# Building the routing tables of a mixture-of-experts layer in four stages of 2, 2, 6 and 6 experts instead of three of 2, 7 and 7

### What is the reference?

```
def moe(x, w_router, router_bias, w_gate, w_up, w_down):
    b, s, d = x.shape
    xt = x.reshape(-1, d)
    scores = jax.nn.sigmoid((xt @ w_router).astype(jnp.float32))
    sel = scores + router_bias.astype(jnp.float32)
    epg = N_EXPERTS // N_GROUPS
    grp = lax.top_k(sel.reshape(-1, N_GROUPS, epg), TOP_K)[0].sum(-1)
    g_idx = jnp.argmax(grp, axis=-1)
    in_grp = (jnp.arange(N_EXPERTS) // epg)[None, :] == g_idx[:, None]
    _, e_idx = lax.top_k(jnp.where(in_grp, sel, NEG), TOP_K)
    w = jnp.take_along_axis(scores, e_idx, axis=-1)
    w = w / w.sum(-1, keepdims=True)
    gates = (jax.nn.one_hot(e_idx, N_EXPERTS, dtype=jnp.float32) * w[..., None]).sum(1).astype(x.dtype)
    y = jnp.zeros_like(xt)
    for e in range(N_EXPERTS):
        hid = jax.nn.silu(xt @ w_gate[e]) * (xt @ w_up[e])
        y = y + gates[:, e:e + 1] * (hid @ w_down[e])
    return y.reshape(b, s, d)
```

### What was edited?

The tables are built in four stages of 2, 2, 6 and 6 experts. The second stage, with index steps of its own, is done in expert 0 ahead of `rows_low(0)`. The third stage stands in expert 0's list on VectorE after `hidden_low(0)` and has its small matmuls and index steps in expert 1; the fourth is built in expert 1, with its index steps after it. The two large tables get another place in the buffer, 6 KB that the first high half of expert 0's up weights used. The first low half of expert 1's gate weights stands ahead of `hidden(0)`. GpSimd waits for the third and fourth lists ahead of the gathers of experts 4 and 10.

```diff
--- before.py
+++ after.py
@@ -208,6 +208,7 @@
         hidT = at(52, DE).rearrange("p (k n) -> p k n", k=KE)
         picks = at(0, 4096).bitcast(BF16).rearrange("p (t e n) -> p t e n", t=NT, e=NE)
         over_w = at(0, 4096)
+        late_picks = at(63, NT * 6 * P // 2).bitcast(BF16).rearrange("p (t e n) -> p t e n", t=NT, e=6)
         HALF = CH // 2
         even_hi = x_hi.rearrange("p k n -> p (k n)")
         odd_hi = one_pass_at("odd_hi", arena_base, CH)
@@ -312,8 +313,8 @@
 
         PER_LAYER = {
             "mo_mm": 8, "mo_read": 8, "ln_ve": NT, "ln_std": NT, "ln_done": NT, "xf_mm": 8, "xf_cp": 8, "lnp_in": 32,
-            "xs_st": 16 * NT, "lnp2_in": 32, "logit_mm": NT, "score": 1, "mask": 1, "pos_mm": 1, "picks": 3,
-            "idx_mm": 3, "idx": 2, "nover": 1, "g_full0": 128, "g_full1": 128, "s_done0": 128, "s_done1": 128,
+            "xs_st": 16 * NT, "lnp2_in": 32, "logit_mm": NT, "score": 1, "mask": 1, "pos_mm": 1, "picks": 4,
+            "idx_mm": 4, "idx": 4, "nover": 1, "g_full0": 128, "g_full1": 128, "s_done0": 128, "s_done1": 128,
             "xt_mm": 32, "xt_hi": 32, "xt_lo": 32, "w_mm": 96, "e_hi": 96, "e_lo": 96, "silu": 16, "hid": 16, "ht_mm": 16,
             "ht_cp": 16, "ht_lo": 16, "y_cp": 32, "y_in0": 32, "y_in1": 32, "y_in2": 32, "y_in3": 32,
             "x_scaled": NT, "y_all": 1, "ln2_rs": NT, "ln2_z": NT, "ln2_ve": NT,
@@ -512,6 +513,11 @@
 
             return L[l]["w_mm"], L[l].value("w_mm", 2 * (p + 1))
 
+        def picks_of(stage):
+
+            e0, e1 = STAGES[stage]
+            return picks[:, :, e0:e1, :] if stage < 2 else late_picks
+
         def load(sp, c, src, kk=KD):
             if c >= SLOTS:
                 sp.wait_ge(*reader_done(c - SLOTS))
@@ -519,7 +525,7 @@
 
         NROW = -(-(NB0 + 2) * RELW // 512)
 
-        STAGES = [(0, 2), (2, 9), (9, NE)]
+        STAGES = [(0, 2), (2, 4), (4, 10), (10, NE)]
         ROUNDS = 6
 
         block = ctx.enter_context(nc.Block())
@@ -792,11 +798,13 @@
 
                 mt = meta.rearrange("p (t e c) -> p t e c", t=NT, e=NE)
                 m.wait(pe, "picks", stage + 1)
-                if stage == 1:
-                    m.wait(pe, "idx", 1)
-                for e in range(*STAGES[stage]):
+                if stage >= 1:
+                    m.wait(pe, "idx", stage)
+                e0, e1 = STAGES[stage]
+                for e in range(e0, e1):
                     for t in range(NT):
-                        ins = mm(ps[7][:, 4 * e:4 * e + 4], picks[:, t, e, :], mt[:, t, e, :], t == 0, t == NT - 1)
+                        ins = mm(ps[7][:, 4 * e:4 * e + 4], picks_of(stage)[:, t, e - e0, :], mt[:, t, e, :],
+                                 t == 0, t == NT - 1)
                 ins.then_inc(m["idx_mm"], 1)
 
             def experts(l):
@@ -851,15 +859,16 @@
                                 ins = mm(ps[5 + half][:, :], hidT_lo[:, k, :], w_hi[:, k - 2 * h, n], False, k == KE - 1)
                         ins.then_inc(m["w_mm"], 1)
 
+                slot_tokens(m, 1)
                 rows_T(0)
                 gate_up(0)
-                slot_tokens(m, 1)
-                slot_tokens(m, 2)
                 rows_T(1)
                 hidden_T(0)
                 gate_up(1)
+                slot_tokens(m, 2)
                 rows_T(2)
                 down(0)
+                slot_tokens(m, 3)
                 hidden_T(1)
                 with pe.Fori(0, ROUNDS) as i:
                     for e in (2, 3):
@@ -1123,7 +1132,7 @@
                     if h == 0:
                         filled(act, base + p, i)
                     if p == 3:
-                        m.wait(act, "idx_mm", len(STAGES))
+                        m.wait(act, "idx_mm", 2)
                     elif p >= 2:
                         m.wait(act, "w_mm", 2 * (p - 2) + h + 1, i, 12)
                     copy(hi_half(p, h), slot(base + p, 1)[:, 0, HALF * h:HALF * (h + 1)]).then_inc(m["e_hi"], 1)
@@ -1452,14 +1461,18 @@
 
                 e0, e1 = STAGES[stage]
                 shape = [P, NT, e1 - e0, P]
-                tt(picks[:, :, e0:e1, :], slot_bf[:, :].unsqueeze(1).unsqueeze(1).broadcast_to(shape),
+                if stage == 2:
+                    L[l].wait(dve, "w_mm", 3)
+                elif stage == 3:
+                    L[l].wait(dve, "idx_mm", 3)
+                tt(picks_of(stage), slot_bf[:, :].unsqueeze(1).unsqueeze(1).broadcast_to(shape),
                    t3(pos_bf, NE)[:, :, e0:e1].unsqueeze(3).broadcast_to(shape), ALU.is_equal).then_inc(L[l]["picks"], 1)
 
-            def rows_from_slots(l, part):
-
-                e0, e1 = STAGES[0] if part == 0 else (STAGES[0][1], NE)
+            def rows_from_slots(l, stage):
+
+                e0, e1 = STAGES[stage]
                 slots_to_rows(link, L[l], "idx_mm", "idx", ps[7][:, 4 * e0:4 * e1], idx_f[:, 4 * e0:4 * e1], e1 - e0,
-                              idxg[:, e0:e1], idxs[:, e0:e1], idx_a[:, e0:e1], count=1 if part == 0 else len(STAGES))
+                              idxg[:, e0:e1], idxs[:, e0:e1], idx_a[:, e0:e1], count=stage + 1)
 
             def rest_of_routing(l):
                 m = L[l]
@@ -1523,6 +1536,9 @@
 
                     for h in range(2):
                         weight_low(down_at(e - 1), h, i)
+                    if e == 1:
+                        rows_from_slots(l, 2)
+                        slots(l, 3)
                     weight_low(gate_at(e + 1), 0, i)
                     hidden(e, i)
                     weight_low(gate_at(e + 1), 1, i)
@@ -1534,20 +1550,21 @@
                 for h in range(2):
                     weight_low(gate_at(0), h)
                 slots(l, 1)
+                rows_from_slots(l, 1)
                 rows_low(0)
                 for h in range(2):
                     weight_low(up_at(0), h)
-                slots(l, 2)
                 rest_of_routing(l)
+                weight_low(gate_at(1), 0)
                 hidden(0)
-                for h in range(2):
-                    weight_low(gate_at(1), h)
-                rows_from_slots(l, 1)
+                weight_low(gate_at(1), 1)
                 rows_low(1)
                 hidden_low(0)
+                slots(l, 2)
                 for h in range(2):
                     weight_low(up_at(1), h)
                 expert(1)
+                rows_from_slots(l, 3)
                 with dve.Fori(0, ROUNDS) as i:
                     for e in (2, 3):
                         expert(e, i)
@@ -1805,6 +1822,10 @@
                 gather(3)
                 for e in range(NE):
                     scatter(e)
+                    if e + 4 == STAGES[2][0]:
+                        m.wait(pool, "idx", 3)
+                    elif e + 4 == STAGES[3][0]:
+                        m.wait(pool, "idx", 4)
                     if e + 4 < NE:
                         gather(e + 4)
```

### What did one profiled run look like?

The page is one execution under the profiler, slowest core; times in us unless marked ns, Lnnn a source line. Parts: engine busy times, 40 slices in busy tenths (PEclk is TensorE's granted clock), DMA queues, the critical chain, the costliest instruction groups (busy, mean ns, idle before and its releaser), DMA issues.

```text
span 1319.6 us, 13557 instructions
## 1 busy us (share of the span) xinstructions
PE 1160.8 (88%) x4933; PEld 841.1 (64%) x4933; DVE 914.0 (69%) x1088; ACT 638.2 (48%) x731; POOL 193.0 (15%) x134
## 2 busy tenths in 40 slices
PE   7999999999489999999618999969958999999950
PEld 6789866545378888888514444424547888888840
DVE  5222054634789889999464899963488998899937
ACT  4321055500568878887333111130156788788831
POOL 3000000000112222111163000000111222221004
PEclk9999999999589999999858999969958999999985
DMA  9763330114179999999941030300417999999823
GB/s 273 227 214 128 128 128 1 42 71 160 62 269 374 376 375 385 380 392 370 358 164 33 0 128 0 128 0 16 177 55 264 388 367 389 384 380 389 311 80 142
DMA packets 60160, 280.66 MB, mean 213 GB/s; under 512 B 8592, under 2 KB 11328, under 8 KB 51747
## 3 DMA queue, kind: packets, MB, share of 16 engines
q1 hardware_dynamic: 42864, 234.89, 47.3%
q0 software_dynamic: 13696, 31.32, 7.0%
q10 hardware_dynamic: 3556, 13.87, 3.1%
HBM read 273.52 MB, written 28.02 MB: 229 GB/s over the span
## 4 chain that ended last, share of the span: by engine, by line
PE 76%; DVE 17%; DMA 3%; ACT 2%; issue 1%; SPq 0%; ACTq 0%; POOLq 0%; DVEq 0%
PE ps L602 70%; DVE arena L1704 8%; PE ps L813 2%; PE ps L705 2%; DMA arena<-Y 1%; PE ps L834 1%; DVE x_tok L1652 1%; DMA Y<-arena 1%; DMA arena<-xs,arena 1%; DVE mv L1644 1%; DVE ring_part L1507 1%; DVE x_tok L1655 1%; DMA arena<-in_x_dram 1%; PE ps L611 1%; DVE stats L1365 0%
## 5 line engine op out<-in xcount | busy, mean ns | idle before, releaser
L1507 DVE TENSOR_TENSOR ring_part<-ring,x_hi 128x2048 fp32r<-128x2048 f32 x96 | 219.5, 2290 | 28.2 <-ACT x_hi L986 27.0
L1507 DVE TENSOR_TENSOR ring_part<-ring,odd_hi 128x2048 fp32r<-128x2048 f32 x92 | 210.3, 2290 | 23.5 <-ACT odd_hi L986 22.4
L986 ACT ACTIVATE x_hi<-ring 128x2048 fp32r<-128x2048 f32 x96 | 184.0, 1921 | 60.3 <-PE ps L602 60.3
L602 PE MATMUL ps<-ring_part,xgT_hi 128*128 128x512 f32 x512 | 202.5, 396 | 0.0
L986 ACT ACTIVATE odd_hi<-ring 128x2048 fp32r<-128x2048 f32 x92 | 176.6, 1922 | 50.3 <-PE ps L602 50.3
L1704 DVE SCALAR_TENSOR_TENSOR arena<-arena 128x512 f32<-128x512 f32 x181 | 121.1, 744 | 0.0
L602 PE MATMUL ps<-x_hi,xgT_hi 128*128 128x512 f32 x256 | 105.2, 411 | 12.4 <-DVE xgT_lo L1500 12.4
L602 PE MATMUL ps<-x_feat,ring 128*128 128x512 f32 x256 | 112.9, 600 | 0.3 <-issue 0.3
L602 PEld LDWEIGHTS ps<-ring_part,xgT_hi 128*128 128x128 f32 x512 | 98.5, 192 | 19.8
L602 PE MATMUL ps<-x_hi,xgT_lo 128*128 128x512 f32 x256 | 102.7, 401 | 0.0
L602 PE MATMUL ps<-ring_part,hidT_hi 128*128 128x512 f32 x256 | 99.9, 390 | 0.0
(11 more groups left out here) (210 smaller groups left out, 1899.0 us busy)
## 6 DMA issues: line engine op xcount, KB each, us to landing
ring<-in_w_gate_dram SPq DMA_DIRECT2D x32, 2048.0 KB, 12.3
ring<-in_w_up_dram SPq DMA_DIRECT2D x32, 2048.0 KB, 12.2
ring<-in_w_down_dram SPq DMA_DIRECT2D x32, 2048.0 KB, 13.0
ring<-in_w_pw_dram SPq DMA_DIRECT2D x6, 2048.0 KB, 15.8
ring<-in_w_in_attn_dram SPq DMA_DIRECT2D x5, 2048.0 KB, 10.7
arena<-Y ACTq DMA_DIRECT2D x16, 512.0 KB, 8.1
bias_rep<-bias_one ACTq DMA_DIRECT2D x1, 4608.0 KB, 17.8
ring<-in_w_out_attn_dram SPq DMA_DIRECT2D x2, 2048.0 KB, 10.9
```

Of the source, the lines that this page charges most:

```text
L602: return pe.matmul(out_, lhsT, rhs, start=first, stop=last)
L986: return act.activation(out_, in_, ACT.Copy)
L1507: tt(slot_part(base + p, 1)[:, 0, n], slot(base + p, 1)[:, 0, n], hi_half(p, h).bitcast(F32), ALU.subtract).then_inc(m["e_lo"], 1)
```

### What were the times without the change?

| what | value |
|---|---|
| median of 3 runs | 1320.1 us (1319.81 to 1321.66) |
| profiled execution | 1322.03 us, span 1319.6 us |
| TensorE (PE) busy | 1160.8 us, 88% |
| VectorE (DVE) busy | 914.0 us, 69% |
| ScalarE (ACT) busy | 638.2 us, 48% |
| GpSimd (POOL) busy | 193.0 us, 15% |
| mean granted TensorE clock | 0.926 of full |

### Faster or slower?

About level: a run takes 0.42% more time than it did.

| | before | after |
|---|---|---|
| median of 7 runs | 1319.81 us (1315.68 to 1321.66) | 1326.11 us (1322.43 to 1327.77) |
| profiled execution | 1322.03 us, span 1319.6 us | 1325.66 us, span 1323.7 us |
| ratio, 95% interval | | 1.0042 [1.0025, 1.0058] |

What follows compares the result with a forecast made beforehand. TensorE bounds the experts, so only its waits at experts 1 and 2 can change; 3.4 us gained at expert 1 is given back through VectorE at expert 2, +0.4 us per layer, +0.8 in all: 1321.5 us, range 1319.0 to 1328.0.

Steps and rivals of the forecast that it cites:

- the likeliest case: Experts 1 and 2, both layers: clock holds, gain at expert 1 given back at expert 2, +0.8 us in all, 1321.5 us.
- gate_up(1) starts 3.4 us earlier: Start of expert 1: low half (2.24 us) and index steps (about 1.2 us) leave; start near 371.7 instead of 375.08 us.
- VectorE holds gate_up(2) back to 0.4 us after its old start: Start of expert 2: VectorE's list lets gate_up(2) start no earlier than about 395.4 us, before 395.06; +0.4 us per layer.
- the clock holds through gaps of some 2.8 us: TensorE's waits ahead of gate_up(1) and gate_up(2): no clock fall, a condition of the +0.8 us in all.
- a fall of the clock in the first gap adds 2.2 us per layer and one in the second 2.2 more: Ahead of gate_up(1): gate_up(1) ends 2 us later, +2.2 us per layer; ahead of gate_up(2): 2.2 us more.
- The slow case: Both gaps of both layers: the clock falls, 2.2 and 2.2 us per layer, 1328.9 us; slower in general had 0.38.
- the table matmuls of the two large stages take 2.7 us: TensorE ahead of gate_up(2): table matmuls take 2.7 us, from 56 in 1.55 us; TensorE still ready before VectorE.
- TensorE's own readiness: Ahead of gate_up(2): TensorE ready near 392.6 us, table matmuls included, while VectorE allows gate_up(2) only from about 395.4.

### Why was the prediction right in its range and missed the likeliest case?

The main cause, with gate_up(e) for the 48 matmuls of expert e with its gate and up weights: the change lets gate_up(1) start 3.4 us earlier, but two six-expert tables, each 3.35 us of VectorE, and one set of index steps, 1.1 us, now stand in VectorE's list between gate_up(1) and gate_up(2), and take those 3.4 us back. What makes the kernel slower than before is TensorE's clock. TensorE, which went into gate_up(2) without a wait, now waits 2.9 us for the rows' low part; behind that wait its granted clock is 0.52 where it was 1.00, and gate_up(2) takes 12.8 us instead of 10.9. The clock also falls behind the 2.7 us wait ahead of gate_up(1), to 0.59, which makes gate_up(2) start another 0.9 us later. Over two layers these come to about 5.4 us, of 5.6 us by which the traces show gate_up(3) late, and 5.5 us by the ratio.

With only the fourth table, its small matmuls and its index steps moved one expert later or more, the kernel took 1316.4 us, 0.35% below the kernel before, against 0.42% above it with the change as made. With 40 matmuls that nobody reads put into the second wait, the one ahead of gate_up(2), the changed kernel took 1322.5 us, 0.12% above; with 40 in the first, ahead of gate_up(1), 1324.7 us, 0.30% above. No run filled both.

The prediction gave 1321.5 us with a range of 1319.0 to 1328.0; measured were 1326.1 us, inside the range, but 5.5 us above the kernel before by the ratio, where the likeliest case had 0.8. Its chance for "within 0.2%" was 0.52 and for slower 0.38. Step by step:

- That gate_up(1) starts 3.4 us earlier: right. It started 3.4 us earlier in both layers, counted from the end of gate_up(0), as one low half of a weight (2.2 us) moved into idle time and the index steps (1.2 us) left the wait.
- That VectorE holds gate_up(2) back to 0.4 us after its old start with the clock up, so that the gain is given back: right in the mechanism and slightly too large. With gate_up(1) at the full clock, by 40 matmuls in the wait ahead of it, gate_up(2) started 27.7 us after the end of gate_up(0), where it had been 27.6 in the kernel before. The terms were close (table 3.3 against 3.35, index steps 1.2 against 1.1, the low part of the rows 1.2 against 1.21). In the changed kernel it started 28.6 us after, as VectorE waited 0.8 us at 382.8 for the slowed gate_up(1) and its table matmuls.
- That the clock holds through gaps of some 2.8 us: this is the step that failed. The prediction took it for its likeliest case; the only fall that it names was behind a 4.8 us wait. The two waits came out at 2.7 and 2.9 us, and the clock fell behind both, in both layers. Filling the second with 40 small matmuls, and nothing else, brought gate_up(2) from 12.8 to 11.2 us and the kernel from 1.0042 to 1.0012 of before. Of the 5.6 us by which the traces show gate_up(3) late, counted from the end of gate_up(0) and summed over both layers, 3.7 stand behind the second wait and some 1.8 come by the first. The trace of the kernel before held a case of this: in the second layer's mixer TensorE idled 2.5 us from 861.7 us on, and the two matmuls behind that wait ran at 0.50.
- That a fall of the clock in the first gap adds 2.2 us per layer and one in the second 2.2 more: both mis-sized. The second was 1.8 us and the first 0.9 us, since VectorE was itself busy until 382.7 us and hid the rest. The slow case was given as 1328.9 us, which is 1320.1 and four times 2.2 and leaves out the 0.8 us for the late start; with it the sum is 1329.7, and both lie above the stated range. So what happened was the case that had been priced outside the range, and the time fell inside because the falls were cheaper. That part was luck.
- That the table matmuls of the two large stages take 2.7 us: too large. A table of six needs 24 and takes 0.75 us, 1.5 for both. It changed nothing in the forecast start, as VectorE was the later one either way. TensorE's own readiness, given as 392.6 us, comes out at 392.1 by the prediction's terms (371.7, the 17.7 us from one gate_up to the next, 2.7).

The Trainium skill, page "TensorE: Matmul & The Clock Gate", section "HAM oscillation — how this bites in real kernels", describes a kernel whose waits between bursts of matmuls let the clock drop to the half rate, so that each burst starts slow. It gives those waits as about 3 to 5 us. The traces here show the same behind shorter waits, 2.7 and 2.9 us, with 0.59 and 0.52 in the stretches behind the two and 1.00 in between.

The gain at the start of expert 1 was real and was lost 20 us later: VectorE is busy for 189 of 210 us in the steady part, which leaves about 1.8 us of each expert's 17.7, so 3.35 us of extra work fits only where VectorE is that far ahead of TensorE. In expert 2, behind the low part of expert 3's rows, it was: there the same table made TensorE wait for nothing.

### What carries over to other kernels?

When side work is moved out of one wait, add up the feeding engine's whole list up to the next point where the leading engine needs it, and compare that with when the leading engine arrives; a start 3.4 us earlier was worth nothing here, since 7.8 us of tables and index steps had been put into VectorE's list behind it. Price a new wait of TensorE twice, by its length and by the slower matmuls behind it: here 2.9 us of waiting cost another 1.8 us. Where the wait can't be removed, matmuls that nobody reads can keep the clock up; 75 of them in the 4.8 us wait of the kernel as it was, with its tables untouched, gave 0.5%, of which the traces account for 4.0 us, 0.3%.

### What did the runs show of the hardware?

- A wait of 2.7 to 2.9 us was enough for the granted clock to fall in all four places of the changed kernel (two in each layer). In the kernel before, one of 2.5 us was enough, in the mixer of the second layer:

```profile
858.00:861.70 3.70, 3.67 (x9) 1.33 (x7) 3.70 (x6) 0.00 (x0) 0.00 (x0) 1.00 0.00 0
861.70:864.20 2.50, 0.00 (x0) 0.00 (x0) 2.32 (x4) 0.00 (x0) 0.00 (x0) 0.97 0.00 0
864.20:866.20 2.00, 1.99 (x2) 0.50 (x2) 0.00 (x0) 0.00 (x0) 0.00 (x0) 0.50 0.00 0
```

- The fall can also come late. With the first wait of the changed kernel filled with 40 matmuls, gate_up(2) began at 393.27 us at the full clock and slowed only 0.9 us later, as the stretches of that kernel show:

```profile
393.20:394.20 1.00, 0.93 (x4) 0.81 (x5) 1.00 (x1) 0.00 (x0) 0.75 (x1) 1.00 1.02 422
394.20:397.60 3.40, 3.40 (x10) 2.69 (x9) 3.40 (x3) 0.00 (x0) 1.89 (x1) 0.52 0.82 305
397.60:406.00 8.40, 8.40 (x39) 6.92 (x38) 6.69 (x10) 6.24 (x4) 0.00 (x0) 0.99 0.56 201
```

- With the second wait of the changed kernel shortened by 40 such matmuls (bf16, 128 columns, 2.40 us together) to 0.7 us, the clock stayed at 1.00.
- The comparison that makes a table runs at about 1.04 ns per element, from 1.22 us for 1024 and 3.35 us for 3072, though its tiles are bf16. The Trainium skill, page "VectorE: DVE Perf Modes", section "What auto-detection actually checks", says that two-source operations double their rate only where every tensor is 16-bit with a step of one, forward or backward. One operand here repeats one value over 128 elements, and the measured rate agrees with the undoubled one.
